# Scattering weighted expert rows onto the residual rows in DRAM with an adding transfer

**Profile.** How to read it: one execution, slowest core, us unless ns; L and a number is a source line. 1 busy time by engine, 2 the same in 40 slices (tenths; PEclk the granted TensorE clock), 3 DMA queues, 4 the chain that set the end, 5 groups by cost and what they waited for, 6 DMA issues and landing times. The chain is left out here.

```text
span 2118.9 us, 26981 instructions
## 1 busy us (share of the span) xinstructions
PE 1813.1 (86%) x10160; PEld 1457.6 (69%) x10168; DVE 1214.6 (57%) x1800; ACT 951.7 (45%) x1452; POOL 704.3 (33%) x384
## 2 busy tenths in 40 slices
PE   4999998788994999998279999887989849999970
PEld 4888976556883777777268899574668737777750
DVE  4431246766426788886464212775663278888855
ACT  4212345345212777775222122643552137777741
POOL 2000001300001899997110000031000029999953
PEclk9999999999995999999689999998899869999995
DMA  7111110040005899996541111000401179999936
GB/s 242 40 60 41 41 41 2 1 169 1 30 40 213 319 363 373 371 359 215 227 123 40 60 41 61 1 1 0 169 1 47 43 262 365 366 365 361 359 131 251
DMA packets 124223, 328.35 MB, mean 155 GB/s; under 512 B 31160, under 2 KB 54968, under 8 KB 121536
## 3 DMA queue, kind: packets, MB, share of 16 engines
q1 hardware_dynamic: 105376, 293.04, 37.9%
q0 software_dynamic: 18720, 33.60, 4.3%
HBM read 306.61 MB, written 54.56 MB: 170 GB/s over the span
## 5 line engine op out<-in xcount | busy, mean ns | idle before, releaser
L2108 DVE TENSOR_TENSOR w_low<-w_raw,w_high 128x2048 fp32r<-128x2048 f32 x130 | 376.3, 2927 | 117.7 <-ACT w_high L2034 117.6
L2034 ACT ACTIVATE w_high<-w_raw 128x2048 fp32r<-128x2048 f32 x192 | 362.8, 1914 | 52.8 <-DMA w_raw<-in_expert_w_up_dram 39.8
L1864 POOL TENSOR_TENSOR w_low<-w_raw,w_high 128x2048 fp32r<-128x2048 f32 x62 | 285.9, 4612 | 45.5 <-ACT w_high L2034 44.3
L1962 PE MATMUL banks<-w_high,xT_hi 128*128 128x512 f32 x512 | 215.4, 421 | 21.4 <-issue 14.9
L1232 POOL MEMSET Cg<- 128x512 f32 x2 | 1.0, 524 | 632.5 <-POOLq L163 632.5
L196 POOL TENSOR_SCALAR ssq<-ssq 128x1 f32<-128x1 f32 x56 | 17.8, 318 | 571.1 <-ACT over L1563 448.2
L1963 PE MATMUL banks<-w_high,xT_lo 128*128 128x512 f32 x512 | 205.0, 400 | 0.0
L1964 PE MATMUL banks<-w_low,xT_hi 128*128 128x512 f32 x512 | 204.4, 399 | 0.0
L475 PE MATMUL banks<-h_hi,w_hi 128*128 128x512 f32 x448 | 179.4, 400 | 10.6 <-DVE h_lo L598 8.0
L476 PE MATMUL banks<-h_lo,w_hi 128*128 128x512 f32 x448 | 177.4, 396 | 0.0
L477 PE MATMUL banks<-h_hi,w_lo 128*128 128x512 f32 x448 | 177.4, 396 | 0.0
(11 more groups left out here) (327 smaller groups left out, 4009.6 us busy)
## 6 DMA issues: line engine op xcount, KB each, us to landing
w_raw<-in_expert_w_gate_dram SPq DMA_DIRECT2D x128, 512.0 KB, 5.7
w_raw<-in_expert_w_up_dram SPq DMA_DIRECT2D x128, 512.0 KB, 14.0
w_raw<-in_expert_w_down_dram SPq DMA_DIRECT2D x64, 1024.0 KB, 16.1
w_ring<-in_w_in_dram SPq DMA_DIRECT2D x18, 1024.0 KB, 5.3
y_rows_in<-y_rows SPq DMA_DIRECT2D x16, 1024.0 KB, 9.2
x_saved<-x_res SPq DMA_DIRECT2D x16, 512.0 KB, 10.3
x_res<-x_saved SPq DMA_DIRECT2D x2, 4096.0 KB, 13.5
wo<-in_w_out_dram SPq DMA_DIRECT2D x2, 4096.0 KB, 23.3
```

The lines of the kernel that those rows point to most:

```text
L1864: nc.gpsimd.tensor_tensor(low[:, n % RAW, :], raw[:, n % RAW, :], high[n % HIGH][:], ALU.subtract).then_inc(low_pool, 1)
L1962: nc.tensor.matmul(out, hi, w_hi[:, :, c, :], start=(part == 0 and c == 0), stop=False)
L2034: nc.scalar.activation(high[n % HIGH][:], raw[:, n % RAW, :], ACT.Copy).then_inc(high_set, 1)
L2108: nc.vector.tensor_tensor(low[:, n % RAW, :], raw[:, n % RAW, :], high[n % HIGH][:], ALU.subtract).then_inc(low_dve, 1)
```

**Starting point.**

| What | Value |
| --- | --- |
| Median of three runs | 2125.4 us |
| Lowest and highest | 2123.45 and 2126.46 us |
| The profiled execution's own time | 2120.84 us |
| Its span in the trace | 2118.9 us |
| Granted TensorE clock, mean | 0.928 of full speed |
| TensorE busy | 1813.1 us, 86% |
| VectorE busy | 1214.6 us, 57% |
| ScalarE busy | 951.7 us, 45% |
| GpSimd busy | 704.3 us, 33% |
| Bytes moved by DMA | 328.35 MB |
| Indirect transfers (software queue) | 33.60 MB, 4.3% of 16 engines' span |

**Task.**

```python
for l in range(DEPTH):                       # 2 layers
    h = rms_norm(x, norm_mix[l])
    y = concat([...four mixers of h @ w_in[l]...])
    x = x + y @ w_out[l]
    h = rms_norm(x, norm_ffn[l])
    # hierarchical_moe: 32 experts, top 2 for each token, blocks of 128 slots of one expert
    #   y_slot = (silu(x_slot @ w_gate[e]) * (x_slot @ w_up[e])) @ w_down[e]
    #   out[token] = sum over its 2 slots of weight * y_slot
    x = x + hierarchical_moe(h, ...)
return rms_norm(x, norm_final)
```

**Modification.** The residual rows x are stored to DRAM in `join` (`d_rows`, with 128 spare rows behind them), and each block's scatter adds its rows onto them. The weights of the slots are brought into slot order by 16 more matmuls and multiplied into the gated hidden rows. Slots with no token go to the spare rows, one for each partition, instead of being skipped. Each scatter waits until the one before has landed, as two blocks can hold the same token. The next norms load x from `d_rows`; `Results`, the two rows for each token and the save of x in the projection are gone. The clearing of the experts' semaphores moves into the next stage's barrier, and each engine reads the number of loop turns earlier.

```diff
@@ Stage.__exit__
+        if self.hold:
+            Stage.held, Stage.held_ctx = self.sems, self.sem_ctx
+            self.ctx.close()
+            return
+        pool_dmas = self.pool_dmas or bool(Stage.held)
+        nums = sorted(s.num for s in self.sems + Stage.held)
...
-class Results:
...
@@ project and final
+                    for t in range(T):
+                        sp.dma_start(k.x[:, t, :], k.d_rows[t * P:(t + 1) * P, :]).then_inc(x_in[t], 16)
...
-                            save(t)
-                            if results and t + 4 < T:
-                                results.load(sp, t + 4)
...
-                    if results and t + 1 < T:
-                        results.add(dve, t + 1)
@@ mla_loads
-        sp.dma_start(k.x[:], k.d_xs[:, :, :]).then_inc(x_back, 16)
+        rows = k.d_rows[0:S].rearrange("(t p) n -> p t n", p=P) if l else k.d_x.rearrange("b (t p) n -> p (b t) n", p=P)
+        sp.dma_start(k.x[:], rows).then_inc(x_back, 16)
@@ join
+                    sp.wait_ge(x_ready, t + 1)
+                    sp.dma_start(k.d_rows[t * P:(t + 1) * P, :], k.x[:, t, :]).then_inc(x_stored, 16)
@@ route
+    def shares_on_pe(pe):
+
+        pe.wait_ge(shares_ready, 1)
+        n = 0
+        for t in range(T):
+            for i in range(2):
+                last = nc.tensor.matmul(k.ps[:, 7, 0:3 * BLK], hotp[:, t, i, :], share[:, t, i].rearrange("p a b -> p (a b)"),
+                                        start=(n == 0), stop=(n == 2 * T - 1))
+                n += 1
+        last.then_inc(shared, 1)
...
+        for j in range(3):
+            link(V.tensor_copy(part_b[:, j], left[:]))
+            if j < 2:
+                link(V.tensor_copy(part_f[:], part_b[:, j]))
+                link(V.tensor_tensor(rest[:], left[:], part_f[:], ALU.subtract))
+                left = rest
+        for j in range(3):
+            ins = V.tensor_tensor(share[:, :, :, j, :], hotb[:], bc(part_b[:, j].unsqueeze(3), P, T, 2, BLK), ALU.mult)
+        ins.then_inc(shares_ready, 1)
+        dve.wait_ge(rows_ready, 1)
+        V.tensor_scalar(k.sums_i[:], k.rows_i[:], k.c("spare"), None, ALU.min)
@@ experts
-                def scatter(s, slots):
-                    pool.indirect_dma_start(k.d_y[:, :], bass.IndirectOffsetOnAxis(slots, axis=0), y[:, s, :], None,
-                                            bounds_check=2 * S - 1, oob_is_err=False).then_inc(y_out[s], 16)
+                def scatter(s, rows):
+                    pool.indirect_dma_start(k.d_rows[:, :], bass.IndirectOffsetOnAxis(rows, axis=0), y[:, s, :], None,
+                                            bounds_check=S + P - 1, oob_is_err=True, compute_op=ALU.add).then_inc(y_out, 16)
...
                     pool.wait_ge(y_act, b + 1)
                     pool.wait_ge(y_dve, b + 1)
-                    scatter(b % 2, k.slots_i[:, b:b + 1])
+                    if b >= 1:
+                        pool.wait_ge(y_out, 16 * b)
+                    scatter(b % 2, k.sums_i[:, b:b + 1])
...
-                def gate(s):
-                    nc.vector.tensor_tensor(hh[:], sg[:], k.ps[:, 2 + s, FF:], ALU.mult).then_inc(h_ready, 1)
+                def gate(s, share):
+                    nc.vector.scalar_tensor_tensor(hh[:], sg[:], share, k.ps[:, 2 + s, FF:], ALU.mult, ALU.mult).then_inc(h_ready, 1)
```

More of the change, by code:

```diff
@@ L101, in constants @@
         "partition": i[:, None],
-        "tile2": np.broadcast_to(np.arange(T) * 2 * P, (P, T)),
-        "twice": np.stack([2 * i + 1, 2 * i + 2], 1),
+        "first_token": np.broadcast_to(np.arange(T) * P, (P, T)),
+        "after": i[:, None] + 1,
+        "spare": S + i[:, None],
         "first_row": np.broadcast_to(np.arange(E) * P, (P, E)),
@@ L137, with __init__ @@
 class Stage:
-    layer = 0
-    def __init__(self, nc, pool_dmas=False):
-        self.nc, self.ctx, self.sems, self.pool_dmas = nc, ExitStack(), [], pool_dmas
+    layer, held, held_ctx = 0, [], None
+    def __init__(self, nc, pool_dmas=False, hold=False):
+        self.nc, self.ctx, self.sems, self.pool_dmas, self.hold = nc, ExitStack(), [], pool_dmas, hold
+        self.sem_ctx = ExitStack()
     def __enter__(self):
@@ L146, in sem @@
     def sem(self, name):
-        s = self.ctx.enter_context(self.nc.semaphore(f"{name}_{Stage.layer}"))
+        s = self.sem_ctx.enter_context(self.nc.semaphore(f"{name}_{Stage.layer}"))
         self.sems.append(s)
@@ L164, in __exit__ @@
         self.ctx.close()
+        self.sem_ctx.close()
+        if Stage.held:
+            Stage.held_ctx.close()
+            Stage.held, Stage.held_ctx = [], None
 def bc(ap, *shape):
@@ L218, in _ @@
                     sp.dma_start(k.x[:, part, :], k.d_x.rearrange("b (t p) n -> p (b t) n", p=P)[:, part, :]).then_inc(k.x_in[m], 16)
+                sp.wait_ge(consts_in, 16)
+                sp.dma_start(k.d_rows[S:, :], k.const[:, 0:D]).then_inc(spare_set, 16)
+                sp.wait_ge(spare_set, 16)
             @block.vector
@@ L256, in _ @@
                 act.wait_ge(trig_done, 1)
-class Results:
[L262 to L280, removed]
 def project(nc, k, l):
     with Stage(nc) as st:
-        results = Results(nc, k, st, over_again(nc, "y_rows_in", [P, 4, 2, D], F32, k.QK_end)) if l else None
+        x_in = [st.sem(f"x_in{t}") for t in range(T)] if l else None
         def x_there(eng, t):
[L290 to L293, removed]
+            eng.wait_ge(x_in[t] if l else k.x_in[4 * t // T], 16)
         params_in, gain_in = st.sem("params_in"), st.sem("gain_in")
@@ L298, in project @@
         turned, ht_hi, ht_lo = st.sem("turned"), st.sem("ht_hi"), st.sem("ht_lo")
-        x_saved, w_hi_set, w_lo_set = [st.sem(f"x_saved{i}") for i in range(T)], st.sem("w_hi_set"), st.sem("w_lo_set")
+        w_hi_set, w_lo_set = st.sem("w_hi_set"), st.sem("w_lo_set")
         w_in_sem = [st.sem("w_in_even"), st.sem("w_in_odd")]
@@ L373, in _ @@
                 row = bass.ds(l, 1)
[L374 to L384, removed]
+                if l:
+                    for t in range(T):
+                        sp.dma_start(k.x[:, t, :], k.d_rows[t * P:(t + 1) * P, :]).then_inc(x_in[t], 16)
+                        if t == 1:
+                            sp.dma_start(k.gain[:], bc(k.norm_mix[row, :], P, D)).then_inc(gain_in, 16)
+                else:
+                    sp.dma_start(k.gain[:], bc(k.norm_mix[row, :], P, D)).then_inc(gain_in, 16)
                 def load_params():
@@ L1500, in _ @@
                     if t + 1 == T:
+                        sp.wait_ge(x_stored, 16 * T)
                         sp.wait_ge(h_stored, 16 * T)
@@ L1619, in route @@
         st.sem("hot_ready"), st.sem("scattered"))
+    shares_ready, shared = st.sem("shares_ready"), st.sem("shared")
+    at = [k.x_end - 4 * T * D]
     def sb(name, shape, dtype=F32):
-        return tmp.enter_context(nc.sbuf_tensor(f"{name}_{Stage.layer}", shape, dtype))
+        size = int(np.prod(shape[1:])) * (2 if dtype == BF16 else 4)
+        tile = nc.alloc_sbuf_tensor_at(f"{name}_{Stage.layer}", shape, dtype, offset=at[0])
+        at[0] += -(-size // 32) * 32
+        assert at[0] <= k.x_end
+        return tile
     gm, gs, gx, m1, m2, ss, e2, den = (sb(f"tok{i}", [P, T]) for i in range(8))
@@ L1641, in route @@
     token = sb("token", [P, T, 2, 2, BLK], BF16)
+    share = sb("share", [P, T, 2, 3, BLK], BF16)
+    wts, rest, part_f = sb("wts", [P, T, 2]), sb("wts_rest", [P, T, 2]), sb("wts_part", [P, T, 2])
+    part_b = sb("wts_parts", [P, 3, T, 2], BF16)
     be, none = sb("be", [P, BLK]), sb("none", [P, BLK])
@@ L1756, in on_dve @@
                              ALU.is_equal))
[L1757 to L1765, removed]
+        V.tensor_scalar(token[:, :, :, 0, :], hotb[:], k.c("after"), None, ALU.mult)
+        V.tensor_tensor(token[:, :, :, 1, :], hotb[:], bc(k.c("first_token").unsqueeze(2).unsqueeze(3), P, T, 2, BLK),
+                        ALU.mult).then_inc(hot_ready, 1)
         dve.wait_ge(exp_out, 1)
@@ L1775, in on_dve @@
         link(V.reciprocal(den[:], den[:]))
-        link(V.tensor_tensor(den[:], den[:], gs[:], ALU.mult))
-        link(V.tensor_tensor(k.wts[:, :, 0], ss[:], den[:], ALU.mult))
-        V.tensor_tensor(k.wts[:, :, 1], e2[:], den[:], ALU.mult).then_inc(routed, 1)
-    return on_act, on_pe, on_dve
+        dve.wait_ge(scattered, 1)
+        link(V.tensor_reduce(be[:], k.ps[:, 2, 0:2 * BLK].rearrange("p (a b) -> p b a", a=2), AX, ALU.add))
+        link(V.tensor_scalar(none[:], be[:], 0.0, float(SKIP), ALU.is_equal, ALU.mult))
@@ new lines, in on_dve, with shares_on_dve @@
+        V.scalar_tensor_tensor(k.rows_i[:], be[:], -1.0, none[:], ALU.add, ALU.add).then_inc(rows_ready, 1)
+    def shares_on_dve(dve):
+        link = linker(dve, st.sem("share_step"))
+        V = nc.vector
+        link(V.tensor_tensor(den[:], den[:], gs[:], ALU.mult))
+        link(V.tensor_tensor(wts[:, :, 0], ss[:], den[:], ALU.mult))
+        link(V.tensor_tensor(wts[:, :, 1], e2[:], den[:], ALU.mult))
+        left = wts
```

(89 more changed lines are left out.)

45 lines of the change are left out of this document (19 added, 26 removed).

**Estimate beforehand.** It took TensorE, GpSimd and the DMA engines as full while the experts run. Sum: 2125 + 110 (bytes) − 38 (savings) + 6 (shares) = 2203 us; predicted 2200 us, between 2090 and 2350, slower 0.77.

**After the run.** Slower: a run takes 3.2% more time than it did.

The changed kernel takes 2196.12 us, the median of four runs (2192.37 to 2197.85), beside 2125.93 us for the kernel before. The ratio is 1.0322, 95% interval 1.0308 to 1.0336. The profiled execution took 2197.85 us, its span is 2195.9 us.

A forecast was written before the change was run, and what follows sets the result against it.

The forecast's parts named there:

- What bounds the stage: Expert stage, both layers, 800 to 840 us: TensorE busy 39.25 of 40 us, GpSimd 37.99, DMA share 1.01; nothing has room.
- 110 us for more bytes: Expert scatters: 25 MB more per layer at 373 GB/s, 134 us for both layers, taken as 110 us for possible headroom.
- The wait for the landing: Expert blocks: scatter lands after 9.3 us, 0.6 us inside the period; slower stretches every block; 14 us gives about 2340 us.
- Savings of 38 us: Behind the experts: no adds, half the bytes, a barrier less; 20 us behind layer 0, 18 us at the end.
- 6 us for the shares: The slots' shares add some 3 us of VectorE work per layer, 6 us in the sum.

**Why the forecast held, and where its steps failed.**

The forecast was 2200 us, slower, and the kernel took 2196 us. The main cause of the loss is the adding transfer: with the same scatter as a plain write (which leaves out the sum), everything else in place, the wait for the scatter before included, the kernel took 2096.34 us, 100 us less. That the forecast came within 4 us is luck in part: the direction and the stage were foreseen, several terms were mis-sized, and their errors cancelled.

**What bounds the stage.** The forecast said that TensorE, GpSimd and the DMA engines have no room while the experts run. TensorE (39.25 of 40 us busy) and GpSimd (37.99) had none. The DMA engines, at a share of 1.0, had room for 128 written rows a block and none for 128 added ones. The two expert stages lost 48.4 and 44.6 us.

**110 us for more bytes.** The size was near (93.0 us measured), but the count behind it had one part wrong and left another effect out. The forecast charged 134 us, 2,048 more written rows and 4,096 read-back rows a layer at 373 GB/s, and took 110 of it. The written rows, about 45 of the 134, came to nothing: with the plain write the same rows go out at 393 GB/s, a block takes 9.9 us as before the change, and the expert stages take 371.8 and 371.4 us beside 373.8 and 373.2. The share of 1.0 had hidden that headroom. The read-back rows, about 90 of the 134, are near the engine time that the add costs: a block's gather and scatter take 3.45 us of all 16 engines with the add and 2.02 us as a plain write, 91 us in 64 blocks. Not all of this becomes time of the kernel: with the add but no wait between neighbouring scatters, even and odd blocks adding onto tensors of their own, the expert stages lost 63 us; the rest of the 93 is the wait, which the sum of the forecast had at nothing.

**Mean load in place of the fullest engine.** The count spread the bytes over 16 engines. For the change as it is this did little harm, since its scatters fill all 128 partitions; it misleads as soon as rows are left out. Skipping the empty slots halves the added rows, and gave only 2191.44 us with the wait and 2163.77 us (beside 2167.32) with neighbouring scatters on two tensors and no wait. The rows left over were, on average, the lower 64 partitions of each block. Moving them by 32 partitions took that last kernel to 2099.9 us, spreading them over all partitions to 2101.68 us. The traces show the uneven load as well: with the rows in the lower partitions the first eight of a scatter's 16 landing steps come 6.5 to 8.8 us after the issue and the last eight after 10.2 to 11.2 us (medians); with the shift they come without a gap, from 8.6 to 10.9 us. The Trainium skill, page "DMA: Bandwidth & Descriptors", section "The descriptor swizzle", gives engine = 8 * (partition >> 6) + ((partition >> 2) & 7) for a 128-partition transfer. By that rule partitions 0 to 63 are engines 0 to 7 alone, and 32 to 95 are all 16 with four rows each; the two runs and the eight-and-eight steps agree with it. The trace does not name the engine of a packet or a step, so that these halves are engines 0 to 7 and 8 to 15 is not shown directly. The spare rows, which stand mostly in the upper partitions, would by this fall on the half with room, which may be why writing them cost no time; no run puts them on the other half.

**The wait for the landing.** The forecast said that anything slower than 9.3 us would stretch each block, because only 0.6 us were left. This was right as a mechanism, but it had no term in the sum of 2200 us. A scatter lands after 11.1 us (median from 760 to 960 us), GpSimd waits 53.3 us of 200 for it, and a block takes 11.8 us. With the wait gone and adds kept, the kernel took 2167.32 us: the wait is worth 29 us on top of the full engines. With even load and skipped slots it is worth 20 us (2121.38 beside 2101.68). The forecast did not see how the wait acts. In each block GpSimd makes one low half of the split weights and VectorE two, and these take turns. The late scatter slips behind VectorE's second low half: 4.6 us of GpSimd, 4.4 of VectorE, then the scatter and the gather, 11.8 in all. With the gather issued ahead of the wait the kernel took 2175.45 us. The Trainium skill, page "SBUF — State Buffer", section "Who interferes with whom", says that a VectorE instruction with two SBUF inputs contends with a GpSimd instruction that reads SBUF. The trace agrees: VectorE's low half takes 2.28 us alone, and 5.95 us when it starts 3.8 us before GpSimd's ends.

**Savings of 38 us.** They measured 25.4 us: 10.8 behind layer 0 (20 forecast) and 14.6 at the end (18 forecast); the first varies, and was 14.1 us with the same code there when the empty slots were skipped. The sixteen adds went, but the wait for the first rows stayed: from the issue of the last scatter to the first use of the rows 15.0 and 16.5 us pass, beside 15.2 and 15.4 us before, although half the bytes are loaded.

**6 us for the shares, and what was missing.** The shares are the slots' weights, brought into slot order. Their work lies within the expert stages and was not measured alone; it does not show in the plain write's stages, which include it and are 2 us shorter than before the change. Missing was the store of the spare rows, on which the first stage now ends. It lands 13.5 us after its issue, the loads of the first projection are issued 8.2 us later, its first matmul runs at 37.93 us instead of 32.60, and layer 0's routing starts 9.4 us later. Not all of the 9.4 is that store: the plain write's kernel, with the same first stages, reached the routing at 650.9 us instead of 656.0.

The sum thus came out right although its terms did not: 110 + 6 us for the experts were 23 us too much, the savings were 13 us too large, and 9 us at the start were missing; these nearly cancel.

**What to carry to other kernels.**

Price an adding transfer by the engine time of its queue: the bytes of the profile leave out what it reads back. Look for a plain write of the same rows before giving up a separate add on an engine with room. When a gather or a scatter is only partly filled, ask which partitions hold the filled rows: a mean share below 1.0 says nothing about the fullest engine, and a shift by 32 partitions was worth 64 us here. Skipping the empty slots and spreading the filled ones, with all else of the change kept and the whole result computed, brought it from 2196 back to 2121 us, level with the kernel before (ratio 0.9955 to 1.0004). The kernel before gathers and scatters half-filled blocks too, with its scatters' landing steps in two groups (5.6 to 7.1 and 8.7 to 9.4 us), and was not run with its rows spread; so this does not say that the change would be level with the best form of the old kernel.

**What the runs showed of the hardware.**

- An added row costs its DMA engines more than twice a written one. A gather and 128 added rows took 3.45 us of 16 engines, the same gather and 128 written rows 2.02 us. Leaving out the half with no token took 1.26 us off the first and 0.54 us off the second, a ratio of 2.3 (an estimate from the queue's shares). With little else under way, behind the last blocks, the scatter landed after 6.0 us with the add and 3.4 us as a plain write (medians of four).
- What an adding transfer reads back is not in the profile's bytes: 337.24 MB with the add and with the plain write.
- A share of the DMA engines of 1.0 is no ceiling: in this stage it went with 367 GB/s in the kernel before and 393 GB/s with the plain write.
- An indirect transfer with its filled rows mostly in partitions 0 to 63 is done in two halves: its 16 landing steps come in two groups of eight, 6.5 to 8.8 and 10.2 to 11.2 us after the issue, and in one group, 8.6 to 10.9 us, with the rows in 32 to 95.
- Skipped slots keep their packets: the indirect queue has 18,720 packets with and without them, 50.36 MB and 33.61 MB.
